# Softmax masks of each head pair: computed once, kept in memory, reloaded in the later layers

## The diff under test

In layer 0 the masks are made as before, and SyncE stores each pair's 128 x 1280 buffer to a new memory tensor `mkd`, after the loads of that pair's values. In layers 1 to 3 ScalarE makes no mask; SyncE loads them into the same two buffers. The load for pair 0 is issued behind the three value loads of pair 0, that for each other pair ahead of the pair's value loads. VectorE's first mask of a pair waits for the load in these layers.

```diff
+        self.MKALL = [self.at(t + 14336 + i * 2560, [1280], BF16) for i in range(2)]
         self.MK = [self.at(t + 14336 + i * 2560, [2, 2, 256], BF16) for i in range(2)]
         self.MK3 = [self.at(t + 14336 + i * 2560 + 2048, [2, 128], BF16) for i in range(2)]
...
         def masks(n):
 
             hp, b = n // 4, n % 4
-            if n >= 32 or b == 0 or hp == 7:
+            if n >= 32 or b == 0 or hp == 7 or l:
                 return
             if b == 1 and hp:
-                eng.wait_ge(sem["masked"], l * 160 + hp * 20)
+                eng.wait_ge(sem["masked"], hp * 20)
+                eng.wait_ge(sem["mks"][(hp + 1) % 2], 16 * ((hp + 1) // 2))
             mask_pair(hp + 1, b - 1)
...
-        for i in range(3):
-            mask_pair(0, i)
+        if l == 0:
+            for i in range(3):
+                mask_pair(0, i)
...
             if b == 0 and i == 0:
-                eng.wait_ge(sem["mk"], 3 * (l * 8 + hp + 1))
+
+                if l:
+                    eng.wait_ge(sem["mkl"][hp % 2], 16 * ((l - 1) * 4 + hp // 2 + 1))
+                else:
+                    eng.wait_ge(sem["mk"], 3 * (hp + 1))
...
+        def store_masks(hp):
+            eng.wait_ge(sem["mk"], 3 * (hp + 1))
+            eng.dma_start(out=d["mkd"][hp], in_=m.MKALL[hp % 2]).then_inc(sem["mks"][hp % 2], 16)
+
+        def load_masks(hp):
+            if hp >= 2:
+                eng.wait_ge(sem["masked"], l * 160 + (hp - 1) * 20)
+            elif hp == 0:
+
+                eng.wait_ge(sem["pe"], v.done["m", l - 1, 7, 3])
+                for i in range(2):
+                    eng.wait_ge(sem["mks"][i], 16 * 4)
+            eng.dma_start(out=m.MKALL[hp % 2], in_=d["mkd"][hp]).then_inc(sem["mkl"][hp % 2], 16)
+
         load_v0(0)
         load_v2(0)
         load_v1(0)
+        if l == 0:
+            store_masks(0)
+        else:
+            load_masks(0)
         for hp in range(1, 8):
+            if l:
+                load_masks(hp)
             load_v0(hp)
             load_v2(hp)
             load_v1(hp)
+            if l == 0:
+                store_masks(hp)
...
+    dram("mkd", [8, 128, 1280], BF16, "Internal")
```

More of the change, by code:

```diff
@@ L1230, in build @@
             "masked", "lnd", "dd", "yb", "ssq0", "ssq", "vsum", "vvar", "vln", "vrstd", "vn", "tanh", "ug", "m")}
-        for name, n in (("evac", 8), ("w", NSLOT), ("sq", 2), ("xs", 8), ("vst", 6), ("vl0", 2), ("os", 8)):
+        for name, n in (("evac", 8), ("w", NSLOT), ("sq", 2), ("xs", 8), ("vst", 6), ("vl0", 2), ("mks", 2), ("mkl", 2), ("os", 8)):
             sem[name] = [one("%s%d" % (name, i)) for i in range(n)]
```

## The program it belongs to

```python
DEPTH = 4; N_HEADS = 16; DILATED_PATTERNS = ((128, 1), (512, 4), (2048, 16))

def dilated_pattern(q, k, v, slopes, window, dilation):
    ...
    s = jnp.einsum('bhrnqd,bhrnkd->bhrnqk', qb, kw) * (Dh ** -0.5)
    s = s - slopes[None, :, None, None, None, None] * (dist * dilation).astype(jnp.float32)
    s = jnp.where(valid[None, None, None], s, NEG_INF)
    ...

def reference(x, ...):
    for layer in range(DEPTH):
        h = rmsnorm(x, g_norm[layer])
        ...
        y_b = dilated_attention(q, k, v) * jax.nn.silu(b_gate)
        ...
        x = x + merged @ w_out[layer]
    return rmsnorm(x, g_final)
```

## Where the time went without the edit

| | us |
|---|---|
| median of 3 runs | 3485.89 (3479.62 to 3495.02) |
| profiled execution, time | 3484.07 |
| profiled execution, span of the slowest core | 3482.5 |
| spans of the 8 cores | 3468.9 to 3482.5 |
| busy PE / DVE / ACT in the span | 3383.0 / 1705.1 / 1644.4 |
| chain that ended last, share of PE | 92% |

### Profiler output for the unedited kernel

One profiled execution on the slowest core, in us unless ns is written; L12 is line 12 of the kernel. 1 busy time (PEld: TensorE's weight loads), 2 busy tenths in 40 slices (PEclk: granted clock), 3 DMA queues, 4 the chain that ended last, 5 costly groups with the idle time before them and its releaser, 6 DMA issues.

```text
span 3482.5 us, 75607 instructions; the slowest of 8 cores (3468.9 to 3482.5 us)
## 1 busy us (share of the span) xinstructions
PE 3383.0 (97%) x28832; PEld 1936.6 (56%) x28832; DVE 1705.1 (49%) x2681; ACT 1644.4 (47%) x2541; POOL 184.5 (5%) x216
## 2 busy tenths in 40 slices
PE   6989999999999999999999999999999999999998
PEld 4656547444666654744476664474447666456443
DVE  3557523543557741444356773244344776225535
ACT  3578625322368851622237884162132888334213
POOL 0000000000000000000000000000010000000000
PEclk9999999999999999999999999999999999999999
DMA  6634322223464332222445342332246353223225
GB/s 175 122 71 96 61 31 38 37 37 46 90 124 96 72 64 37 37 37 26 60 110 117 69 99 37 41 45 28 35 62 145 69 108 74 35 37 40 34 37 133
DMA packets 443675, 235.96 MB, mean 68 GB/s; under 512 B 204480, under 2 KB 433984, under 8 KB 443328
## 3 DMA queue, kind: packets, MB, share of 16 engines
q0 software_dynamic: 216448, 109.07, 24.8%
q1 hardware_dynamic: 226880, 122.07, 12.7%
HBM read 306.61 MB, written 33.55 MB: 98 GB/s over the span
## 4 chain that ended last, share of the span: by engine, by line
PE 92%; DVE 3%; DMA 2%; issue 2%; ACT 1%; POOL 0%; DVEq 0%; ACTq 0%; POOLq 0%; SPq 0%
PE ps L192 92%; DMA arena<-w_in 2%; DVE arena L900 1%; DVE arena L851 1%; ACT arena L589 1%; DVE arena L825 1%; DMA arena<-vd 0%; POOL arena L1123 0%; DVE arena L947 0%; DVE arena L1027 0%; DVEq L829 0%; DVEq L1226 0%; DVE arena L834 0%; DVEq L842 0%; ACTq L593 0%
## 5 line engine op out<-in xcount | busy, mean ns | idle before, releaser
L192 PE MATMUL ps<-arena 128*128 128x512 bf16 (+5 forms) x28832 | 3383.0, 280 | 87.2 <-ACT arena L589 27.0
L192 PEld LDWEIGHTS ps<-arena 128*128 128x128 bf16 (+1 forms) x28832 | 1936.6, 103 | 1533.3 <-issue 297.8
L589 ACT ACTIVATE arena<-ps 128x512 bf16<-128x512 f32 (+3 forms) x1700 | 1254.6, 756 | 1572.8 <-PE ps L192 1552.3
L825 DVE TENSOR_TENSOR arena<-ps,arena 128x512 bf16<-128x512 f32 (+2 forms) x768 | 523.1, 690 | 911.4 <-PE ps L192 872.0
L825 DVE TENSOR_TENSOR arena<-arena 128x1024 bf16<-128x1024 bf16 (+2 forms) x1032 | 631.5, 623 | 324.1 <-ACT arena L589 301.8
L589 ACT ACTIVATE arena<-arena 128x512 bf16<-128x512 f32 (+3 forms) x556 | 277.0, 532 | 160.4 <-DVE arena L825 127.1
L1123 POOL DMA_DIRECT2D arena<-w_in x144 | 126.3, 879 | 2182.6 <-PE ps L192 2181.7
L900 DVE CAST arena<-ps 128x512 bf16<-128x512 f32 x128 | 88.5, 691 | 219.4 <-PE ps L192 219.4
L1027 DVE SCALAR_TENSOR_TENSOR arena<-arena,ps 128x512 bf16<-128x512 bf16 x128 | 87.9, 686 | 68.8 <-ACT arena L589 68.8
L851 DVE SCALAR_TENSOR_TENSOR arena<-arena 128x512 bf16<-128x512 f32 (+1 forms) x160 | 107.9, 745 | 5.3 <-ACT arena L589 5.3
L869 DVE CAST arena<-ps 128x512 bf16<-128x512 f32 x64 | 43.9, 686 | 129.5 <-PE ps L192 125.8
(11 more groups left out here) (9 smaller groups left out, 11.1 us busy)
## 6 DMA issues: line engine op xcount, KB each, us to landing
arena<-w_in POOLq DMA_DIRECT2D x144, 512.0 KB, 7.2
arena<-vd SPq DMA_DIRECT2D x96, 768.0 KB, 7.8
vd<-arena SPq DMA_DIRECT2D x128, 192.0 KB, 2.0
arena<-w_o POOLq DMA_DIRECT2D x32, 512.0 KB, 6.0
arena<-x SPq DMA_DIRECT2D x8, 1024.0 KB, 22.3
arena<-w_pb POOLq DMA_DIRECT2D x16, 512.0 KB, 5.9
arena<-w_pa POOLq DMA_DIRECT2D x16, 512.0 KB, 5.9
out<-arena SPq DMA_DIRECT2D x16, 512.0 KB, 3.0
```

The costliest lines, as they stand in the source:

```text
L192: return eng.matmul(out, lhsT=lhsT, rhs=rhs, start=start, stop=stop, skip_group_check=True)
L589: return eng.activation(out=out, in_=in_, func=func, scale=scale)
L825: return eng.tensor_tensor(out=out, in0=a, in1=b, op=op)
```

## Expected

The prediction took TensorE to bound the attention (busy 258.16 of 269.0 us in layer 1). Stalls of 16.1 us less 1 us credit gave +15 us: 3501 us, range 3490 to 3511.

## Measured

The kernel now needs 0.98% more time.

The changed kernel took 1.0098 times as long as the one before (95% interval 1.0058 to 1.0137), about 34 us more: 3518.93, 3520.74 and 3536.0 us, against a median of 3489.14 us for the kernel before in four runs (the median of 3528.37 us over all its runs includes a fourth run, of 3831.82 us, in which the cores of a die ran at a lower clock). In the traces the median span of the cores of a die went from 3476.9 us to 3510.8 and 3511.2 us, again 34 us. The prediction had said 3501 us, with a range up to 3511.

A forecast was written before the change was run, and what follows sets the result against it.

The forecast's parts named there:

- Direction and place: Start of each attention from layer 1 on: TensorE loses time to pair 0's mask load, +15 us in all; later pairs' loads free.
- The value of the freed ScalarE time: Masks in layers 1 to 3: 46 us of ScalarE work taken away, but off the path, credited 1 us in all.
- when the value loads ahead of the mask land: Start of layer 1's attention: third value load VL1 lands near 992 us, the mask load near 993.3.
- stalls of 5.9, 5.4 and 4.8 us: TensorE's predicted losses at the attention starts of layers 1, 2 and 3, 16.1 us in sum.
- The mask load's own share: Pair 0's mask load behind VL1: 0.33 MB at some 280 GB/s, 1.2 us.
- The handover: Layer 1's attention start: VL1 is handed over at 987.6 us, and only then is the mask load issued.
- the prediction's other side: Attention starts: mask load overtakes queued value loads, lands by 988.5; loss 1 us a layer, 3485 us; no separate chance given.

## Looking back

### Why the kernel became slower, and what the prediction got wrong

**The main cause: a small load queued behind big ones.** The changed kernel took 1.0098 times the time before (1.0058 to 1.0137), some 34 us more. In layers 1 to 3 VectorE's first mask of the attention waits for the mask load of head pair 0, which SyncE issues behind three value loads of 0.79 MB. In the profiled execution VectorE waits 9.3 to 10.8 us for it at each of the three starts on the slowest core, and since VectorE empties PSUM bank 4 in program order behind that mask, TensorE stands still for 8.7 to 10.2 us. With the masks of pair 0 made by ScalarE again, and the other 21 loads kept, the kernel took 1.0005 times the time before (0.9988 to 1.0023); with only pair 0's masks loaded it took 1.0089 (1.0068 to 1.0109); with that one load issued ahead of the value loads, 1.0008 (0.9995 to 1.0021). The value loads alone do most of it: the kernel before, with no mask stored or loaded but VectorE's first mask held until the third value load has landed, took 1.0104 (1.0080 to 1.0129).

**Direction and place: right.** The prediction said that the loss is at the start of each attention from layer 1 on, by the load of pair 0, and that later pairs' masks arrive in time. All eight cores of the changed kernel's profiled execution show exactly three waits of VectorE for mask loads, and no fourth.

**The value of the freed ScalarE time: right within what was measured.** The prediction credited 1 us for 46 us of freed work, since TensorE waited for ScalarE only 1.7 us in layer 1's attention. The 46 us was the sum of instructions that overlap; after the change ScalarE was 38.3 us less busy. A kernel with neither masks nor mask loads in layers 1 to 3, which multiplies there by whatever the mask buffers hold, took 0.9985 times the time before (0.9969 to 1.0002). A middle of 5 us is more than 1 us, but the interval includes both. Its TensorE waited 27.1 us for ScalarE over the whole span in the mean of the cores, against 26.8 us before the change: the freed time was off the path.

**The step that failed: when the value loads ahead of the mask land.** The prediction took the third value load to land near 992 us, 4.4 us after it was handed over, and the mask load 1.3 us after that, 5.7 us for both. From this it reckoned with stalls of 5.9, 5.4 and 4.8 us, 16.1 us in all. In the mean of the cores TensorE's waits for the copy of bank 4 rose from 23.1 to 48.0 us, 24.9 us. In the changed kernel's profiled execution, over the 24 starts (three layers on eight cores), the third value load landed 5.6 to 10.4 us after its handover, 8.0 us in the mean, and the mask load 0.7 to 1.8 us behind it, 0.9 us in the mean. That is 8.9 us instead of 5.7 at each start, 9.5 us in three, and 8.8 us are what the sum missed of the wait. The mask load's own share was sized well enough; the landing of the third value load was not.

The trace of the kernel before already held the right number. Its third value load of layer 1, on the very core that was read, was issued at 981.23 us and handed over at 987.60; the view of its line has the time from issue to landing, and below it stands the mask load of the changed kernel in the chain (start, duration):

```profile
DMA to landing us min/median/max: 12.5/12.5/12.5
...
987.99 6.94 DMA arena<-mkd
```

So that value load landed at 993.7, 6.1 us after its handover, and not near 992. Over all 24 starts of the kernel before it took 4.9 to 9.8 us, 7.3 us in the mean: the core that was read was also one of the quicker ones. The same shows where VectorE is made to wait for it: in the kernel before with that wait alone, on its slowest core, it landed 6.5 us after its handover (984.36 to 990.83).

The handover was read off one core and one execution too. The second and third value load together took 12.07 us there to hand over, and 14.65 us on the same core in the changed kernel. Over the 24 starts they took 8.2 to 12.7 us before (mean 10.7) and 8.6 to 14.7 us after (mean 11.3). In the mean this adds little, but a time that varies by 4 us where it cost nothing became a part of TensorE's path.

The Trainium skill, on the page DMA: Bandwidth & Descriptors, section Queues, rings and completion order, says that each DMA engine consumes the descriptors of a queue in ring order, and that completion is nevertheless not first in, first out for all that one engine has issued. The traces agree with the order: at all 24 starts the mask load landed behind the third value load. So the prediction's other side, that the small load overtakes the value loads and the time stays at 3485 us, did not happen.

**The clock: missed altogether.** The sum counted the stall and not what follows it. These are windows of the changed kernel around the stall of layer 1 (from:to, length, busy time of PE, PEld, DVE, ACT and POOL with instructions, granted clock, DMA share, GB/s):

```profile
984.00:986.00 2.00, 2.00 (x16) 0.87 (x17) 0.27 (x1) 1.86 (x2) 0.00 (x0) 1.00 0.95 236
986.00:988.00 2.00, 0.92 (x30) 0.81 (x27) 0.00 (x0) 1.54 (x3) 0.00 (x0) 1.00 0.89 228
988.00:990.00 2.00, 0.00 (x0) 0.00 (x0) 0.00 (x0) 0.47 (x1) 0.00 (x0) 1.00 0.52 122
990.00:992.00 2.00, 0.00 (x0) 0.00 (x0) 0.00 (x0) 0.00 (x0) 0.00 (x0) 0.87 0.98 249
992.00:994.00 2.00, 0.00 (x0) 0.00 (x0) 0.00 (x0) 0.00 (x0) 0.00 (x0) 0.50 1.00 285
994.00:996.00 2.00, 0.00 (x0) 0.00 (x0) 0.91 (x2) 0.00 (x0) 0.00 (x0) 0.50 1.04 330
...
997.20:999.00 1.80, 1.80 (x6) 0.42 (x8) 0.99 (x2) 0.00 (x0) 0.00 (x0) 0.50 0.08 22
999.00:1001.00 2.00, 2.00 (x8) 0.51 (x8) 0.00 (x0) 1.02 (x1) 0.00 (x0) 0.50 0.00 0
1001.00:1003.00 2.00, 2.00 (x46) 1.73 (x46) 1.57 (x3) 1.02 (x1) 0.00 (x0) 0.82 0.00 0
1003.00:1005.00 2.00, 2.00 (x33) 1.36 (x30) 0.41 (x1) 1.02 (x1) 0.00 (x0) 1.00 0.05 8
```

The granted clock falls from 1.00 to 0.50 (2.4 to 1.2 GHz) while TensorE idles (986.92 to 997.13 us), and stays there for some 4 us after it works again. The 86 matmuls that follow, in the chain before the change and after it:

```profile
989.64 6.77 PE ps L192 x86
...
997.13 8.78 PE ps L193 x86
```

At the starts of layers 2 and 3 they took 8.72 and 8.13 us, so the three pieces together lost 5.3 us on this core. Over the whole span its TensorE was busy 5.1 us longer for the same matmuls; the mean of the cores is 5.8 us. The Trainium skill, on the page TensorE: Matmul & The Clock Gate, section Part 1: The HAM clock gate (the "warmup" mystery), says that the array's clock is halved when the array has been idle. The trace agrees: it shows 0.50 from 992 to 1001 us, in the stall and behind it.

**The account.** In the mean of the cores: 24.9 us more waiting for the copy behind the late masks, 5.8 us of slower matmuls, and 3.4 us more waits for values (1.5 to 4.9 us), together 34.1 us; the mean span of the cores rose by 34.3 us (3476.25 to 3510.54). The forecast of 15 us missed 8.8 us of wait, 5.8 us of clock and 3.4 us of values, and its credit of 1 us isn't seen. That the values' 3.4 us comes from the added traffic is not shown: of the kernels without the loss, the one with no mask loads at all had a mean of 3.5 us there, and the one with pair 0's load ahead of the value loads 7.6 us.

### What to carry to other kernels

When work is moved from an engine with slack to a DMA, ask first what the DMA queue already holds at the moment the data is needed: a load of 0.33 MB behind three of 0.79 MB cost three stalls of TensorE of 8.7 to 10.2 us on the slowest core, and the same load in front of them cost nothing measurable. Nor did it gain anything there (1.0008 times the time before): the work that it replaced was off the path. Take the landing of the loads ahead of it from the trace's time from issue to landing (12.5 us for the third value load before the change), not from when they were handed over or from when the DMA engines look busy, and look at several cores. Add to a forecast stall of TensorE of this size the matmuls that follow at half clock, here 1.4 to 2.0 us a stall.

### What the runs showed of the hardware that was not expected

- A mask load that was issued first in the burst, when the stores of the values had landed and none of the value loads was ahead of it, still did not land in 3 us: with pair 0's load ahead of the value loads it took 6.1 to 10.7 us from issue to landing, with value and weight loads under way beside it.
- A stall of 8.46 us with no mask load in the kernel (VectorE's first mask held for the third value load) also brought the granted clock to 0.50 and the next 86 matmuls to 8.50 us (6.77 us before): the clock loss belongs to the stall, whatever the reason.
- With the masks of three layers neither made nor loaded, ScalarE, busy for 83% of layer 1's attention before (222.63 of 269.0 us), had 46 us of instructions less to do. The time fell by no more than 11 us, and by the middle of the interval 5 us.
